# One group of late modulation goes from the output projection to the feed-forward head

## The edit

Late groups 0 to 9 stay in the mixer. The output projection gets three groups instead of four, 24 chunks spread over the same 28 half tiles, and the head three instead of two: each of the eight places in the head gets three chunks where it had two. The sums of the three groups in the head go to banks 4, 5 and 6, ahead of the third and the fourth tile pair and behind the last.

```diff
 LATE1 = 10 * LPG
-LATE2 = 4 * LPG
-LATE3 = 2 * LPG
+LATE2 = 3 * LPG
+LATE3 = 3 * LPG
 LSUM = 2
 LATE_AT = [2 + n * 48 // LATE1 for n in range(LATE1)] + [ZH + 1 + n * 28 // LATE2 for n in range(LATE2)]
...
 for _j in range(GRP):
     for _q in range(2):
-        HEAD_LATE[_j, _q] = [LATE1 + LATE2 + 4 * _j + 2 * _q + _i for _i in range(2)]
+        HEAD_LATE[_j, _q] = [LATE1 + LATE2 + 6 * _j + 3 * _q + _i for _i in range(3)]
...
             for g in range((LATE1 + LATE2) // LPG, (LATE1 + LATE2 + LATE3) // LPG):
                 dve.wait_ge(m_late, LGT * (g + 1))
-                ins = late_cols(MOD_EARLY + LGT * g, LGT, bank(4 + g % 2))
+                ins = late_cols(MOD_EARLY + LGT * g, LGT, bank(4 + g - (LATE1 + LATE2) // LPG))
...
             for jj in range(1, GRP):
-                if jj == GRP - 1:
-                    late_tile((LATE1 + LATE2) // LPG, 0, LGT, bank(4))
+                if jj >= 2:
+                    late_tile((LATE1 + LATE2) // LPG + jj - 2, 0, LGT, bank(2 + jj))
                 up(jj, (4 * jj, None), 0)
                 up(jj, (4 * jj, None), 1)
-            late_tile((LATE1 + LATE2) // LPG + 1, 0, LGT, bank(5))
+            late_tile((LATE1 + LATE2) // LPG + 2, 0, LGT, bank(6))
```

## What the kernel has to compute

```python
mod = silu(c) @ w_mod + b_mod                 # (2048) @ (2048, 6 * 2048)
sh_a, sc_a, gt_a, sh_f, sc_f, gt_f = split(mod, 6)
z  = (rmsnorm(x) * (1 + sc_a) + sh_a) @ w_in
o  = concat(attention_a(z), attention_b(z)) @ w_out
x  = x + gt_a * o
h2 = rmsnorm(x) * (1 + sc_f) + sh_f
u  = causal_conv(h2 @ w_up, width 3)          # (2048) @ (2048, 2 * 5632)
x  = x + gt_f * ((silu(u_gate) * u_val) @ w_down)
y  = rmsnorm(x)
```

## The kernel as it stood

| what | value |
|---|---|
| time, median of 3 runs | 2742.48 us (2741.48 to 2748.51) |
| the profiled execution's own time | 2740.53 us |
| its span | 2738.8 us |
| TensorE matmul busy | 2592.2 us (95%) |
| VectorE busy | 1641.2 us (60%) |
| ScalarE busy | 1010.4 us (37%) |
| GpSimd busy | 643.4 us (23%) |

### Its profile

How to read it: one execution, slowest core, us unless ns; L and a number is a source line. 1 busy time by engine, 2 the same in 40 slices (tenths; PEclk the granted TensorE clock), 3 DMA queues, 4 the chain that set the end, 5 groups by cost and what they waited for, 6 DMA issues and landing times.

```text
span 2738.8 us, 50324 instructions
## 1 busy us (share of the span) xinstructions
PE 2592.2 (95%) x19815; PEld 2452.4 (90%) x19815; DVE 1641.2 (60%) x2890; ACT 1010.4 (37%) x2015; POOL 643.4 (23%) x534
## 2 busy tenths in 40 slices
PE   5679999999998997799999999999999999999997
PEld 2258889888988997799999999999999999999997
DVE  5889889974446887864444454445444544444454
ACT  4556666664344335432222222222222222222224
POOL 3777777771002543510000000000000000000003
PEclk8799999999999998999999999999999999999998
DMA  8766556562224663443322333232232332332331
GB/s 290 240 210 181 186 176 181 181 169 63 57 56 138 170 175 91 140 123 93 92 79 79 93 93 87 84 94 87 84 89 83 93 92 78 94 91 80 92 94 69
DMA packets 416208, 324.94 MB, mean 119 GB/s; under 512 B 44410, under 2 KB 360218, under 8 KB 414880
## 3 DMA queue, kind: packets, MB, share of 16 engines
q1 hardware_dynamic: 410032, 302.55, 37.5%
q0 software_dynamic: 5248, 14.56, 1.7%
q10 hardware_dynamic: 688, 4.47, 0.4%
HBM read 307.67 MB, written 14.07 MB: 117 GB/s over the span
## 4 chain that ended last, share of the span: by engine, by line
PE 77%; DVE 8%; POOL 4%; issue 4%; DMA 3%; ACT 2%; SPq 1%; ACTq 0%; POOLq 0%; DVEq 0%
PE ps L1590 24%; PE ps L1592 23%; PE ps L1591 23%; DVE late_f L1285 3%; PE ps L1679 2%; PE ps L1645 2%; DMA w_raw<-in_w_out 2%; DMA w_raw<-in_w_mod 1%; POOL oT L724 1%; POOL xT L622 1%; ACT w_hi L828 1%; DVE w_lo L1194 1%; POOL xT L627 1%; DVE oT L1285 1%; PE ps L1663 1%
## 5 line engine op out<-in xcount | busy, mean ns | idle before, releaser
L1590 PE MATMUL ps<-x_hi,w_hi 128*128 128x272 f32 x4480 | 1317.2, 294 | 45.3 <-DVE w_lo L1194 25.0
L1592 PE MATMUL ps<-x_hi,w_lo 128*128 128x272 f32 x4480 | 1302.9, 291 | 0.0
L1591 PE MATMUL ps<-x_lo,w_hi 128*128 128x272 f32 x4480 | 1292.9, 289 | 0.0
L1590 PEld LDWEIGHTS ps<-x_hi,w_hi 128*128 128x128 f32 x4480 | 849.7, 190 | 62.4 <-issue 28.1
L1591 PEld LDWEIGHTS ps<-x_lo,w_hi 128*128 128x128 f32 x4480 | 851.1, 190 | 0.0
L1592 PEld LDWEIGHTS ps<-x_hi,w_lo 128*128 128x128 f32 x4480 | 848.5, 189 | 0.0
L1194 DVE TENSOR_TENSOR w_lo<-w_raw,w_hi 128x1024 fp32r<-128x1024 f32 x432 | 546.3, 1292 | 346.8 <-ACT w_hi L828 345.8
L828 ACT ACTIVATE w_hi<-w_raw 128x1024 fp32r<-128x1024 f32 x432 | 441.8, 1056 | 745.1 <-PE ps L1592 561.6
L1591 PE MATMUL ps<-y_lo,w_hi 128*128 128x272 f32 x1408 | 407.3, 289 | 0.0
L1590 PE MATMUL ps<-y_hi,w_hi 128*128 128x272 f32 x1408 | 405.7, 288 | 0.0
L1592 PE MATMUL ps<-y_hi,w_lo 128*128 128x272 f32 x1408 | 405.0, 288 | 0.0
(11 more groups left out here) (201 smaller groups left out, 2182.6 us busy)
## 6 DMA issues: line engine op xcount, KB each, us to landing
w_raw<-in_w_mod SPq DMA_DIRECT2D x192, 512.0 KB, 4.6
w_raw<-in_w_up SPq DMA_DIRECT2D x176, 512.0 KB, 4.8
w_raw<-in_w_down SPq DMA_DIRECT2D x88, 512.0 KB, 4.4
w_raw<-in_w_in SPq DMA_DIRECT2D x56, 512.0 KB, 3.9
w_raw<-in_w_in SPq DMA_DIRECT2D x32, 256.0 KB, 3.7
w_raw<-in_w_out SPq DMA_DIRECT2D x16, 512.0 KB, 5.3
w_raw<-in_w_out SPq DMA_DIRECT2D x64, 128.0 KB, 4.0
x_transposed<-xT SPq DMA_DIRECT2D x4, 1088.0 KB, 5.9
```

The source lines that it names most:

```text
L1590: pe.matmul(out[:, 0:n], hi_w, hi_x, start=first, stop=False)
L1591: pe.matmul(out[:, 0:n], hi_w, lo_x, start=False, stop=False)
L1592: return pe.matmul(out[:, 0:n], lo_w, hi_x, start=False, stop=last)
```

## Measured

Slower: a run takes 0.52% more time than it did.

| what | before | after |
|---|---|---|
| time, median of 6 runs | 2742.7 us (2739.92 to 2748.51) | 2754.72 us (2753.06 to 2759.72) |
| ratio to before | | 1.0052 (95%: 1.0040 to 1.0064) |
| span of the profiled execution | 2738.8 us | 2752.1 us |
| TensorE matmul busy | 2592.2 us | 2592.2 us |
| VectorE busy | 1641.2 us | 1641.3 us |

The kernel became slower by 12.0 us; the two profiled executions differ by 13.3 us. No engine has more work. The time went where the same work stands, and the trace can be cut into stages by a few VectorE instructions.

The account below looks back on a forecast made before the run. The prediction took TensorE as nearly full in the projection and, in the head, as waiting for VectorE's low parts behind late accumulates: 2742.5 + 24 (head) - 5 (projection) = 2761 us, with 2752 to 2771 us holding it 8 times in 10.

Parts of the forecast that it names:

- The head gets 24 us longer: Feed-forward head: sixteen more accumulates of 1.5 us come onto the path ahead of TensorE's tiles, adding 24 us.
- the clock: Feed-forward head: more stalls may also lower TensorE's granted clock; no size given.
- The gaps are not slack but part of the round: Head: VectorE's gaps, 11.7 us in all, end with w_hi and move along with the round, so they absorb nothing.
- The accumulate's 1.5 us: Head: VectorE's accumulate instruction takes 1500 ns on average while GpSimd adds beside it; sixteen make 24 us.
- about all a lighter VectorE can give back: Output projection: TensorE is nearly full, so less VectorE work there gives back only about 5 us.
- The count of missing matmuls: Output projection: 1158 matmuls in 150 us where 1198 would fit; the 40 missing are 5 us.
- may add a little: Output projection's first 45 us: some further gain possible, though the chunks that stay still take something; no size given.
- The other side: Head and projection: gaps take 11.7 of the 24 us, projection gives back 15, about 2740 us; within 0.3%: 0.09.

## Review

### Why the prediction was right in its direction and off in its terms

The kernel was forecast slower, 2761 us with a range of 2752 to 2771 us; it measured 2754.72 us, 12.0 us above the kernel before. **The main cause of the slowdown** is that the eight chunks that came into the feed-forward head stand on its critical path: VectorE accumulates them, in turns with GpSimd's adds, ahead of the low parts of the weights that TensorE waits for. The head grew by 27.7 us, while the output projection, which they left, became only 11.7 us shorter.

- **The head gets 24 us longer, since VectorE's accumulates stand ahead of the low parts that TensorE waits for.** It grew by 27.7 us: 24.9 us of late work on VectorE, as forecast, and 2.9 us by which the gaps ahead of `w_lo` became longer. A gap ends with `w_hi`, which ScalarE starts when TensorE is through its first half tile, and TensorE was slower ahead of the two gaps that grew. Behind its longest wait (17.3 us in one piece; before 10.6 us) it made 28 matmuls in the 6 us from 1109 to 1115 us at a granted clock of 0.51, about the lower of its two levels (1.2 GHz); the kernel before made 16 so, from 1112.6 to 1117.5 us. In and ahead of the second of these gaps, from 1143 to 1153 us, the granted clock was 0.76 and 0.89, where the kernel before had 1.00 (1140 to 1155 us). That the clock alone makes these 2.9 us was not tested. The prediction named the clock, but put no time on it.
- **The gaps are not slack but part of the round.** Right: with more late work they did not shrink, they went from 11.7 to 14.6 us.
- **The accumulate's 1.5 us was put on VectorE's account.** The prediction saw GpSimd adding beside it, but counted only what VectorE's instructions take. The size held, the owner did not. With VectorE's accumulates of one chunk at each place cut to 8 columns, only half of the head's growth went away (13.7 us in the trace; the kernel took 2745.13 us); an instruction of 8 columns still took 1.08 us beside an add of GpSimd, and `w_lo` still took 2.3 instead of 1.2 us. With GpSimd's adds cut and VectorE left whole the accumulate took 0.80 us and the kernel 2725.5 us. A late chunk costs the head the alternation of VectorE and GpSimd, not VectorE's work alone.
- **The step that failed: "about all a lighter VectorE can give back" in the projection is 5 us.** The projection gave back 11.7 us, and only about 2 us of it by a lighter VectorE. With VectorE's accumulates cut for as many chunks as the change took away, the kernel before gained 1.9 us (2737.96 us against 2739.81 us); with their loads cut to a sixteenth, nothing; with all of their work cut, but with their turn in the four load slots and in the queue of loads kept, nothing (1.0013 times before). With the turns taken away and all the work kept it gained 8.9 us (2731.68 us against 2740.55 us). The projection was held back by the round of four slots and one queue of loads, in which the weights' load stands behind a late load that waits for its slot; a round of 12.1 us left no room beside 12.0 us of matmuls. The count of missing matmuls was read from 900 to 1050 us; the first 45 us (310 matmuls before, 338 after, 28 at 0.125 us or 3.5 us) were set aside with "may add a little", and the 16 matmuls with which TensorE sums the group that left were counted there as useful work (an estimate of 1.7 us, since 16 of them in a row took 1.68 us in one run).
- **The other side: about 2740 us, if the gaps were slack and the projection gave back 15 us.** The projection went a good part of that way, the gaps not at all.

That the total came near is partly luck, since two errors partly met: 3.7 us too little for the head's growth, 6.7 us too little for what the projection gave back. Another 2.5 us of the traces' difference lie in the loop, where the one profiled execution of the kernel before lost matmuls.

### What to carry to other kernels

Before work is moved from one stage to another, ask of each stage what a unit of it costs there: in one it was a turn of a buffer in an ordered queue of loads, in the other the instructions themselves. A turn is not seen in any engine's busy time; look in the chain of waits for a round of release, issue, landing and use that is as long as the round of the bottleneck. To tell a turn from its work, take the turn away and keep the work, and the other way round.

### What was not expected of the hardware

GpSimd, busy for only 23% of the span, sets the price of VectorE's work beside it: 45 adds of 1605 ns on GpSimd nearly doubled 45 accumulates of VectorE (796 to 1499 ns) and the `w_lo` subtractions among them (1.23 to 2.3 us). By its medians the kernel with GpSimd's adds cut in the head took 29 us less than the changed one, more than twice what the change cost.
